# Down weights of a ring of experts loaded through ScalarE's queue instead of SyncE's

### What is the reference?

```python
D_MODEL = 1024; N_EXPERTS = 32; D_EXPERT = 256
h = jax.nn.silu(jnp.einsum('nd,edf->nef', t, wg)) * jnp.einsum('nd,edf->nef', t, wu)
h = h * comb[:, :, None]                 # comb: zero but for two experts of each token
y = jnp.einsum('nef,efd->nd', h, wd)     # wg, wu: exp_gate, exp_up (32, 1024, 256); wd: exp_down (32, 256, 1024)
```

### What was edited?

The loads of down weights from expert 7 on leave SyncE's program and go to ScalarE's. ScalarE issues the load for expert w in its step e = `held_by(w)` + 1, behind the copy of the turned h; it has waited for `dn` of that expert there already. SyncE is left with gate and up. Sizes, buffers and semaphores of the loads stay; the down loads of buffers 4 and 5 are still cut into three transfers.

```diff
@@ block.sync
                 sp.wait_ge(S("gu"), held_by(e) + 1)
                 load_gu(buf(e), e)
 
-            def next_dn(e):
-
-                sp.wait_ge(S("dn"), held_by(e) + 1)
-                load_dn(buf(e), e)
-
-            next_gu(7)
-            next_gu(8)
-            next_dn(7)
-            next_dn(8)
-            next_gu(9)
-            for e in range(10, NE):
+            for e in range(7, NE):
                 next_gu(e)
-                next_dn(e - 1)
-            next_dn(NE - 1)
             sp.wait_ge(S("ov"), 1)
@@ block.scalar
+            def next_dn(b, e):
+
+                rows = a["exp_down"][0].rearrange("e (j p) d -> p e j d", p=P)[:, bass.ds(e, 1)].rearrange("p e j d -> p (e j) d")
+                if b < 4:
+                    act.dma_start(wdn[b].rearrange("p (j d) -> p j d", j=2), rows).then_inc(S(f"ewd{b}"), 16)
+                else:
+                    for t, (j, c0, c1) in zip(dn_parts[b], ((0, 0, D), (1, 0, 512), (1, 512, D))):
+                        act.dma_start(t, rows[:, j, c0:c1]).then_inc(S(f"ewd{b}"), 16)
+
             for e in range(NE):
                 act.wait_ge(S("gu"), e + 1)
                 if e:
@@
                     act.wait_ge(S("dn"), e)
                 act.wait_ge(S("hT_ps"), e + 1)
                 A(hT, bank[4][:, 0:128], ACT.Copy).then_inc(S("hT"), 1)
+                for w in range(7, NE):
+                    if held_by(w) == e - 1:
+                        next_dn(buf(w), w)
```

### What does the profiler show before the change?

How to read it: one execution, slowest core, us unless ns; L and a number is a source line. 1 busy time by engine, 2 the same in 40 slices (tenths; PEclk the granted TensorE clock), 3 DMA queues, 4 the chain that set the end, 5 groups by cost and what they waited for, 6 DMA issues and landing times.

```text
span 807.1 us, 18412 instructions
## 1 busy us (share of the span) xinstructions
PE 761.7 (94%) x7180; PEld 476.2 (59%) x7180; DVE 447.3 (55%) x1171; ACT 239.4 (30%) x591; POOL 74.7 (9%) x86
## 2 busy tenths in 40 slices
PE   4999999999999999999999989999899999999784
PEld 4666666666666666666666655455555555555441
DVE  3365677777767867777777847145224332222226
ACT  4224353452453433433524523130000011000012
POOL 3000000400000000000000000000223222222100
PEclk9999999999999999999999999999999999999998
DMA  9342161860251151431601914968999999999965
GB/s 254 98 125 84 28 162 39 156 186 12 65 160 26 44 153 26 106 91 26 182 16 28 374 36 149 392 246 335 331 392 395 398 400 399 397 391 391 400 280 195
DMA packets 117079, 160.81 MB, mean 199 GB/s; under 512 B 27917, under 2 KB 92231, under 8 KB 110360
## 3 DMA queue, kind: packets, MB, share of 16 engines
q1 hardware_dynamic: 100244, 147.57, 52.3%
q0 software_dynamic: 6000, 8.55, 4.2%
q10 hardware_dynamic: 10789, 4.06, 1.9%
HBM read 154.43 MB, written 15.73 MB: 211 GB/s over the span
## 4 chain that ended last, share of the span: by engine, by line
PE 83%; DMA 6%; SPq 4%; DVE 2%; ACT 2%; issue 2%; POOL 0%; ACTq 0%; POOLq 0%; DVEq 0%
PE bank L782 23%; PE bank L1190 11%; PE bank L953 5%; PE bank L1197 5%; PE bank L1087 4%; PE bank L788 4%; PE bank L1031 4%; PE bank L1183 3%; DMA shared<-in_exp_up 2%; SPq L553 2%; PE bank L886 2%; PE bank L754 2%; PE bank L895 2%; PE bank L816 1%; PE bank L983 1%
## 5 line engine op out<-in xcount | busy, mean ns | idle before, releaser
L782 PE MATMUL bank<-xnT,wall 128*128 128x320 f32 x656 | 195.4, 442 | 2.5 <-ACT vecs L1381 2.5
L782 PEld LDWEIGHTS bank<-xnT,wall 128*128 128x128 f32 x656 | 118.5, 189 | 49.2 <-issue 5.0
L2144 DVE SCALAR_TENSOR_TENSOR vecs<-vecs,bank 128x128 f32<-128x128 f32 x32 | 9.2, 288 | 115.8 <-ACT vecs L1592 115.8
L953 PE MATMUL bank<-xnT,wall 128*128 128x320 f32 x128 | 47.9, 456 | 0.3
L1592 ACT ACTIVATE vecs<-bank 128x128 f32<-128x128 f32 x32 | 8.9, 277 | 119.2 <-PE bank L1190 119.2
L1190 PE MATMUL bank<-vecs,scratch 128*64 128x256 f32 x352 | 40.4, 382 | 3.2 <-DMA vecs<-in_exp_up 2.1
L1190 PE MATMUL bank<-scratch 128*64 128x256 f32 x320 | 38.4, 395 | 4.7 <-DMA scratch<-in_exp_up 3.3
L2135 DVE COPY vecs<-bank 128x512 f32<-128x512 f32 x32 | 22.1, 691 | 35.9 <-PE bank L1197 35.9
L677 POOL DMA_INDIRECT merged<-xn2d,gidx x4 | 3.7, 920 | 413.1 <-DVE gidx L2091 412.2
L683 POOL DMA_INDIRECT ybuf<-vecs,sidx x30 | 30.8, 1027 | 70.4 <-DVE vecs L2135 65.3
L1183 PEld LDWEIGHTS bank<-consts_sb,merged 64*128 64x128 f32 x240 | 28.8, 199 | 13.6 <-issue 13.6
(11 more groups left out here) (426 smaller groups left out, 1359.5 us busy)
## 6 DMA issues: line engine op xcount, KB each, us to landing
wall<-in_w_in SPq DMA_DIRECT2D x58, 512.0 KB, 5.2
vecs<-in_exp_gate SPq DMA_DIRECT2D x11, 1024.0 KB, 12.7
vecs<-in_exp_up SPq DMA_DIRECT2D x11, 1024.0 KB, 17.0
scratch<-in_exp_gate SPq DMA_DIRECT2D x10, 1024.0 KB, 16.1
scratch<-in_exp_up SPq DMA_DIRECT2D x10, 1024.0 KB, 19.8
scratch<-in_exp_down SPq DMA_DIRECT2D x6, 1024.0 KB, 17.8
shared<-in_exp_gate SPq DMA_DIRECT2D x10, 512.0 KB, 17.0
shared<-in_exp_up SPq DMA_DIRECT2D x10, 512.0 KB, 18.5
```

The lines of the kernel that those rows point to most:

```text
L782: q = mm(tpbank(L, name), wbuf[name][:, k, :], xnT[:, k, :], start=(k == 0), stop=(k == KC - 1))
L953: q = mm(tpbank(L, "gr"), wbuf["gr"][:, k, :], xnT[:, k, :], start=(k == 0), stop=(k == KC - 1))
```

### How long did it take before?

| | before |
|---|---|
| median of 3 runs | 811.02 us (809.57 to 815.21) |
| profiled execution, its own time | 808.99 us |
| span of the profile | 807.1 us |
| TensorE matmuls busy | 761.7 us (94%) |
| VectorE busy | 447.3 us (55%) |
| ScalarE busy | 239.4 us (30%) |
| moved by DMA | 160.81 MB |

### What was expected?

The prediction took the landing of the last experts' gate and up loads, with DMA engines fully busy, to set the end. It summed 811 + 5.2 - 1 to about 815 us, range 806 to 822.

### Did it help?

The kernel now needs 0.59% more time.

| | before | changed |
|---|---|---|
| median | 810.82 us (809.32 to 815.21, 7 runs) | 815.42 us (813.98 to 817.75, 7 runs) |
| ratio to before | 1 | 1.0059, 95% interval 1.0035 to 1.0083 |
| profiled execution, its own time | 808.99 us | 815.73 us |
| span of the profile | 807.1 us | 813.8 us |

The change makes the kernel 0.6% slower. In the profile after, gate and up products are line 1178 (before: 1190), and down products line 1185 (before: 1197).

The account below looks back on a forecast made before the run.

Parts of the forecast that it names:

- Two limits close together: Late experts: TensorE needs 6.75 us per expert, loading its 3 MB takes about 7.9 us at 401 GB/s.
- the end set by the landing of gate and up: Last experts: how early their gate and up weights land sets the end; TensorE's waits were 7.2 us over six experts.
- No gain from SyncE no longer waiting for down products: SyncE's load queue: it already holds 16 to 28 us of work, so the dropped wait starved nothing.
- Turns by packet, a third for down: DMA queues: if engines alternate by packet, 8 KB against 4 KB or less, down gets about a third of the bandwidth.
- queues that share bytes equally: DMA queues: down runs up to five experts ahead, TensorE stalls at expert 27; 820 us, no separate chance given.
- The sum: Whole kernel: 811 us before, plus 5.2 us, less 1 us, gives about 815 us.
- 2 MB more ahead of gate and up 30: Load order at expert 30: 3 MB instead of 5 MB stand behind its gate and up, 5.2 us later at 401 GB/s.
- 1 us given back: Kernel end: experts 28 and 29 queue at TensorE's pace, the scatter after 29 meets emptier queues; 1 us off.
- ScalarE's issues cost little: ScalarE: the extra load issues cost little, as it is idle over 3 us between its two activations.

### Why was the prediction right?

**The main cause.** Down weights land earlier than TensorE needs them, and gate and up of the last experts, which set the end, land later: expert 30 starts at 781.79 instead of 772.51 us. The kernel with one queue as before and only the order of its loads changed, down of e + 1 behind gate and up of e, takes 813.91 us against 810.04, a ratio of 1.0057 (1.0034 to 1.0081); the change has 1.0059 (1.0035 to 1.0083). Delaying the down loads by two experts, with both queues kept, brings 811.28 us against 810.11 and a ratio of 1.0017 (0.9999 to 1.0035). The order is thus shown to be enough. In the profiled executions the one-queue kernel is 4.4 us longer than the kernel before and the changed kernel 6.7 us; whether the second queue adds some of those 2.3 us isn't settled, as the intervals of the ratios are as wide as that.

**Two limits close together, and the end set by the landing of gate and up: right.** The loads of an expert take longer than its 6.75 us on TensorE: before, experts 30 and 31 start 7.8 us apart (772.51 and 780.28). The weights loaded ahead hide this until expert 23 (before: 26), and from there on TensorE waits for up weights at almost every expert, 11.7 us in all where it was 7.2.

**No gain from SyncE no longer waiting for down products, as its queue was full all the same: right.** The DMA engines moved 394 and 396 GB/s in windows where they had moved 396 and 401. Nothing was to be won there.

**Turns by packet, a third for down: right.** In 20 us (640 to 660) SyncE's queue had 673 packets and ScalarE's 669, with 4.89 and 2.57 MB. Cutting the rows of gate and up from 8 to 4 KB, at the same bytes, gave down 2.94 MB in that window and a time of 819.77 us. The prediction had named 820 us for queues that share bytes equally, but with expert 30 starting near 780 us, 7.5 us later than before, which by itself makes 818.5; there it started at 785.91. That the times agree is in part luck. "DMA: Bandwidth & Descriptors" of the Trainium skill, in Queues, rings and completion order, states that each DMA engine goes round its queues at the granularity of a packet. The trace agrees in the counts, 673 to 669. The packets counted here are single rows; how many of them make up one turn, the counts don't show.

**The sum, 2 MB more ahead of gate and up 30 (5.2 us) less 1 us given back: its total held, a term was missing.** Three lines give what the DMA engines moved from 560 us to the start of expert 30 (772.51, 781.79 and 779.37 us): in the kernel before, the changed kernel, and the one-queue kernel with the new order.

```profile
DMA packets 21044, 83.08 MB, mean 391 GB/s; under 512 B 4876, under 2 KB 4876, under 8 KB 15773
...
DMA packets 21868, 85.25 MB, mean 384 GB/s; under 512 B 4964, under 2 KB 4964, under 8 KB 16567
...
DMA packets 21897, 85.27 MB, mean 389 GB/s; under 512 B 4960, under 2 KB 4960, under 8 KB 16629
```

The 2 MB are there: 2.17 million bytes more went ahead of expert 30, which is 5.6 us at 391 GB/s. But expert 30 starts 9.3 us later. The rest is a lower rate, 384 GB/s instead of 391 over these 222 us, some 4 us that the sum had at nothing. About 3 us of that come from two windows: 351 and 375 GB/s at 580 to 600 and 600 to 620 us, against 389 and 396. The one-queue kernel has the same bytes and 389 GB/s, and starts expert 30 6.9 us later than before. What was given back was 2.6 us, not 1: SyncE's reload of the rows, which waits for the last scatter, began 2.4 us after that scatter's issue instead of 5.3, as less was left to move by then (47 GB/s at 788 to 790 us, against 168 at 780 to 782 before). 9.3 less 2.6 is the 6.7 us between the two spans; the medians of seven runs are 4.6 us apart, as the profiled run of before was faster than all seven. So 4.2 us were forecast and 4.6 measured although some 4 us of lower rate weren't in the sum; that the other two differences made up for them is luck, the direction and the bytes are not.

**ScalarE's issues cost little: the reason given was wrong, the price right.** The prediction took them to fit into ScalarE's idle time. Most of the 41 took 0.33 to 0.46 us, but seven took 1.17 to 5.69 us. The longest held the tanh back and cost TensorE a wait of 2.02 us and a stretch at the lower clock; the next longest (4.54 us) held the tanh of expert 26 until 754.15 us. They don't decide the time. The one-queue kernel has no such issue and the same ratio, and the kernel with rows of 4 KB, whose longest issue was 0.63 us, is slower. TensorE would soon have waited for weights in any case: in the one-queue kernel it does so from 704.72 us on.

**Left open.** Why the rate was lower from 580 to 620 us isn't known. At 580 to 590 us the three queues had 256, 261 and 256 packets, so the small packets of gathers and scatters took a full third of the turns. It isn't a price of two queues as such: with down loads two experts later the windows at 580 to 620 us have 393 and 390 GB/s, and with one queue and down weights ahead the first of them has 375.

### What carries over to other kernels?

When the DMA engines are saturated, as here, moving loads to a second queue doesn't make them faster (385 GB/s from 560 to 780 us, 389 before); it changes who is served first, and the queue with the larger packets gets the larger part. Ask which bytes stand ahead of the load that TensorE needs next, for the last few stages above all, and start a load on a queue of its own no earlier than it must be. Too late can cost more than too early: here loads two experts later cost nothing measurable, three later cost 0.85%, and the early loads of the change 0.6%.

### What did the runs show of the hardware?

- Equal numbers of packets from two queues with work (673 and 669, 775 and 776, 872 and 870 in windows of 20 us), whatever their size, were forecast; that a third queue joins as an equal partner, with packets mostly under 512 bytes, was not: 256, 261 and 256 in 10 us, at 328 GB/s in all instead of 384 before.
- A load's issue can hold the engine that issues it: 5.69 us for one of 256 KB on ScalarE, where the same kind takes 0.46 us otherwise, and 4.54 us for another. It happened with several down loads outstanding, and with the loads issued two experts later none took over 0.46 us.
- A wait of 2.02 us of TensorE at 703.8 to 705.8 us was followed by products at the lower clock level, 5.09 us instead of 3.67; the same happened behind the wait of 2.50 us for expert 24 (5.36 us), but not behind this kernel's waits for up weights of 1.17 to 1.87 us. In the kernel with rows of 4 KB it happened behind one of 1.85 us and not behind one of 2.63 us, so the length of the last wait alone doesn't tell it.
